# Weight sums of the gate stage computed by VectorE instead of GpSimd, with loads and softmax steps in another order

**Trace summary.** The page is one execution under the profiler, slowest core; times in us unless marked ns, Lnnn a source line. Parts: engine busy times, 40 slices in busy tenths (PEclk is TensorE's granted clock), DMA queues, the critical chain, the costliest instruction groups (busy, mean ns, idle before and its releaser), DMA issues.

```text
span 2132.0 us, 38695 instructions
## 1 busy us (share of the span) xinstructions
PE 2068.9 (97%) x13575; PEld 1968.3 (92%) x13575; DVE 1059.7 (50%) x2627; ACT 685.1 (32%) x2276; POOL 425.8 (20%) x517
## 2 busy tenths in 40 slices
PE   5999999999999999999999999999989989999999
PEld 3889999999999999999999999999989988998897
DVE  3544333334444344444432345366668867666664
ACT  4643333333333333333354111143343342110010
POOL 2222112111111111111111655421223200000000
PEclk9999999999999999999999999999999999999999
DMA  9755775664645646455343665578897476444441
GB/s 346 259 173 186 223 216 187 207 205 152 196 157 183 196 152 188 153 175 175 101 118 104 194 202 184 185 208 206 223 273 178 130 219 237 164 145 135 150 132 61
DMA packets 292925, 387.96 MB, mean 182 GB/s; under 512 B 26213, under 2 KB 251829, under 8 KB 291342
## 3 DMA queue, kind: packets, MB, share of 16 engines
q1 hardware_dynamic: 237945, 343.48, 51.9%
q10 hardware_dynamic: 54812, 42.33, 6.9%
HBM read 277.54 MB, written 196.40 MB: 222 GB/s over the span
## 4 chain that ended last, share of the span: by engine, by line
PE 86%; DVE 5%; issue 2%; DMA 2%; ACT 2%; SPq 2%; POOL 2%; ACTq 0%; DVEq 0%; POOLq 0%
PE a_pp L1106 13%; PE a_pp L1104 13%; PE a_pp L1105 13%; PE g_bank L1104 4%; PE pp L1104 4%; PE pp L1106 4%; PE pp L1105 4%; PE g_bank L1105 3%; PE g_bank L1106 3%; PE c_py L1104 3%; PE c_py L1106 3%; PE c_py L1105 3%; PE c_pa L1105 2%; PE c_pa L1106 2%; PE c_pa L1104 2%
## 5 line engine op out<-in xcount | busy, mean ns | idle before, releaser
L1104 PE MATMUL a_pp<-a_wH,hH 128*128 128x384 f32 x1520 | 527.9, 347 | 5.8 <-DVE qkv L1746 5.2
L1106 PE MATMUL a_pp<-a_wH,hL 128*128 128x384 f32 x1520 | 515.4, 339 | 0.0
L1105 PE MATMUL a_pp<-a_wL,hH 128*128 128x384 f32 x1520 | 513.8, 338 | 0.0
L1532 POOL TENSOR_TENSOR a_rs<-a_ms,a_mhalf 128x2 f32<-128x2 f32 (+1 forms) x204 | 140.6, 689 | 839.6 <-DVE a_ms L1735 839.6
L1104 PEld LDWEIGHTS a_pp<-a_wH,hH 128*128 128x128 f32 x1520 | 286.5, 189 | 9.7 <-ACT qkv L1630 4.4
L1735 DVE TENSOR_SCALAR a_ms<-a_ss 128x2 f32<-128x2 f32 (+1 forms) x204 | 34.5, 169 | 522.9 <-ACT a_junk L1624 522.8
L1105 PEld LDWEIGHTS a_pp<-a_wL,hH 128*128 128x128 f32 x1520 | 286.8, 189 | 0.0
L1106 PEld LDWEIGHTS a_pp<-a_wH,hL 128*128 128x128 f32 x1520 | 285.9, 188 | 0.0
L1624 ACT ACTIVATE a_junk<-a_pp 128x128 f32<-128x128 f32 x384 | 106.4, 277 | 543.4 <-PE a_pp L1106 537.2
L1104 PE MATMUL g_bank<-hH,aH 128*128 128x258 f32 x896 | 256.3, 286 | 10.9 <-DVE hL L690 3.4
L1105 PE MATMUL g_bank<-hL,aH 128*128 128x258 f32 x896 | 254.2, 284 | 0.0
(11 more groups left out here) (290 smaller groups left out, 3984.8 us busy)
## 6 DMA issues: line engine op xcount, KB each, us to landing
out_dram<-in_state_kv_w_dram SPq DMA_DIRECT2D x64, 1023.5 KB, 5.8
qkv_dram<-qkv SPq DMA_DIRECT2D x192, 192.0 KB, 2.1
qkv_in<-qkv_dram SPq DMA_DIRECT2D x192, 192.0 KB, 2.6
a_wst<-in_w_in_dram SPq DMA_DIRECT2D x38, 512.0 KB, 7.1
gl<-gT_dram SPq DMA_DIRECT2D x64, 264.0 KB, 4.1
gT_dram<-out ACTq DMA_DIRECT2D x64, 257.0 KB, 7.3
w<-in_w_in_dram SPq DMA_DIRECT2D x64, 256.0 KB, 5.5
out_dram<-in_state_kv_w_dram SPq DMA_DIRECT2D x8, 2044.0 KB, 11.8
```

The lines of the kernel that those rows point to most:

```text
L1104: nc.tensor.matmul(out, sH, mH, start=(i == 0), stop=False)
L1105: nc.tensor.matmul(out, sH, mL, start=False, stop=False)
L1106: last = nc.tensor.matmul(out, sL, mH, start=False, stop=(i == len(terms) - 1))
L1532: nc.gpsimd.tensor_tensor(rs[0:rows, s % 2, :], ms[0:rows, s % 2, :], mhalf[0:rows, :], ALU.pow).then_inc(powered, 1)
```

**Old kernel.**

| | before |
|---|---|
| median of 3 runs | 2133.79 us (2131.77 to 2134.61) |
| the profiled execution | 2133.79 us, its span 2132.0 us |
| granted TensorE clock, mean | 0.996 |
| busy: TensorE / VectorE / ScalarE / GpSimd | 97% / 50% / 32% / 20% of the span |
| chain that ended last | 86% TensorE, 5% VectorE, 2% DMA, 2% ScalarE, 2% GpSimd |
| gate stage (products of `g_bank`) | 1396.4 to about 1751 us |

**Reference program.**

```python
proj = h @ w_in                      # h: 2056 x 1024; the last 2048 columns are g_a and g_b
...
s = jnp.einsum('bshe,bsjhe->bshj', q, kg)      # dilated_attn_sample: scores against the carried keys
lse = jax.nn.logsumexp(s, axis=-1)
p = jnp.exp(s - lse[..., None])
o = jnp.einsum('bshj,bsjhe->bshe', p, vg)
...
ya = (a * jax.nn.silu(z_a)) @ w_a_out
yb = (p * jax.nn.silu(z_b)) @ w_b_out
m = jax.nn.sigmoid(g_a) * ya + jax.nn.sigmoid(g_b) * yb
return x + gate[:, None] * (m @ w_out)
```

**Modification.** GpSimd's `weight_sums` moves to VectorE: the sums of stage 0 ahead of the first low parts, those of stage s+1 behind the third product (i == 2) of stage s. The loads of the weights of stages 2 and 15 are issued later in SyncE's program (for stage 2 behind the keys of sample 1 and a copy, for stage 15 behind the two loads of `ol`), three of the four blocks of stage 9 earlier. In stage 8 the maximum and the exponentials come one product earlier (behind product 4), the scaling of the probabilities one product earlier (behind product 6 of stage 8); the transposes of the probabilities come at product 1 of stage 9 instead of 3. The transposes of the sample rows in stage 13 come at product 5 instead of 6. In the last stage the third piece of output weights and the low part of the attention rows change places.

```diff
--- before.py
+++ after.py
@@ -373,8 +373,8 @@
                         sp.wait_ge(made_ready, unit * 4 + n + 1)
                         sp.dma_start(comb_dram[p, which, :, k, :], made[buf][:, :]).then_inc(made_stored, 16)
 
-                def keys(b, groups=range(GROUPS)):
-                    for g in groups:
+                def keys(b):
+                    for g in range(GROUPS):
                         if b:
                             sp.wait_ge(scored, (b - 1) * GROUPS + g + 1)
                         sp.dma_start(kt[g][:, :], carried(g, b, 0)).then_inc(k_landed[g], 16)
@@ -453,15 +453,9 @@
                 def stage(branch_inputs, gates, load_weights):
 
                     for s in range(GS):
-                        if s == 0:
-                            keys(1, (0,))
-                            gate_weights(2, range(3))
-                            keys(1, (1,))
-                            gate_weights(2, (3,))
-                            keys(1, (2,))
-                        if s + 1 < GS and s not in (0, 1, GP, GP + 6):
+                        if s + 1 < GS and s not in (0, GP):
                             gate_weights(s + 1)
-                        if 0 < s < NS - 1:
+                        if s + 1 < NS:
                             keys(s + 1)
                         if s < NS - 1 or s == GP + 2:
                             shifted_copy(sp, v, 0, min(s, NS - 1), bulk)
@@ -473,8 +467,10 @@
                             sp.dma_start(scn[:, :], snew_dram.rearrange("b h g -> (b h) g")).then_inc(snew_moved, 16)
                         if s == GP - 1:
                             for i in range(1, NP):
+                                if i == 5:
+                                    gate_weights(GP + 1, range(3))
                                 if i == 6:
-                                    gate_weights(GP + 1)
+                                    gate_weights(GP + 1, (3,))
                                 sp.wait_ge(g_done, NP * s + i)
                                 install(1, i)
                         if s == GP:
@@ -491,7 +487,6 @@
                         for b in {GP + 2: (2, 3), GP + 3: (4, 5), GP + 4: (6, 7)}.get(s, ()):
                             values(b)
                         if s == GP + 5:
-                            gate_weights(s + 2)
                             sp.wait_ge(aTs_ready, 1)
                             sp.wait_ge(late, 48)
                             for i in range(2):
@@ -557,18 +552,6 @@
                     chained(nc.gpsimd.tensor_tensor(c, hi(K2, 0), b, ALU.subtract))
                     nc.gpsimd.tensor_tensor(c, c, lo(K2, 0), ALU.add).then_inc(made_ready, 1)
 
-                def weight_sums(s):
-
-                    pool.wait_ge(g_landed, 64 * (s + 1))
-                    if s:
-                        pool.wait_ge(g_lo, NP * s)
-                    nc.gpsimd.tensor_tensor(w4[:, 4, :, :], w4[:, 2, :, :], w4[:, 3, :, :], ALU.add).then_inc(g_sum, 1)
-                    pool.wait_ge(g_sum, 4 * s + 1)
-                    nc.gpsimd.tensor_tensor(w4[:, 2, :, :], w4[:, 0, :, :], w4[:, 2, :, :], ALU.subtract).then_inc(g_sum, 1)
-                    nc.gpsimd.tensor_tensor(w4[:, 5, :, :], w4[:, 4, :, :], w4[:, 0, :, :], ALU.subtract).then_inc(g_sum, 1)
-                    pool.wait_ge(g_sum, 4 * s + 3)
-                    nc.gpsimd.tensor_tensor(w4[:, 6, :, :], w4[:, 1, :, :], w4[:, 5, :, :], ALU.subtract).then_inc(g_sum, 1)
-
                 pool.sem_inc(w_hi, 2)
                 for n in range(2, NF):
                     token_sums(n - 2)
@@ -578,8 +561,6 @@
                         for x in at["done_late"]:
                             pool.sem_clear(x)
                     split_hi(n, n % 2)
-                for s in range(GS):
-                    weight_sums(s)
                 m["gpsimd"](pool)
 
             @block.vector
@@ -716,6 +697,19 @@
                         dve.wait_ge(dve_saw, SUMS * s + 5)
                         nc.vector.tensor_tensor(out_2(3), here, u4, ALU.add).then_inc(dve_saw, 1)
 
+                def weight_sums(s):
+
+                    dve.wait_ge(g_landed, 64 * (s + 1))
+                    if s:
+                        dve.wait_ge(g_lo, NP * s)
+                    nc.vector.tensor_tensor(w4[:, 4, :, :], w4[:, 2, :, :], w4[:, 3, :, :], ALU.add).then_inc(g_sum, 1)
+                    dve.wait_ge(g_sum, 4 * s + 1)
+                    nc.vector.tensor_tensor(w4[:, 2, :, :], w4[:, 0, :, :], w4[:, 2, :, :], ALU.subtract).then_inc(g_sum, 1)
+                    nc.vector.tensor_tensor(w4[:, 5, :, :], w4[:, 4, :, :], w4[:, 0, :, :], ALU.subtract).then_inc(g_sum, 1)
+                    dve.wait_ge(g_sum, 4 * s + 3)
+                    nc.vector.tensor_tensor(w4[:, 6, :, :], w4[:, 1, :, :], w4[:, 5, :, :], ALU.subtract).then_inc(g_sum, 1)
+
+                weight_sums(0)
                 for i in (1, 3, 4):
                     token_lo(0, i)
                 for i in range(NP):
@@ -741,11 +735,13 @@
                                 token_lo(0, 5)
                             if s == GP and i < 3:
                                 token_lo(1, 3 + i)
+                            if i == 2 and s + 1 < GS:
+                                weight_sums(s + 1)
                             for n in READY_AT.get(i, ()) if s + 1 < GS else ():
                                 weight_lo(s + 1, n)
                             if s == GP - 1 and i == 5:
                                 token_lo(1, 1)
-                            if s == GP and i == 5:
+                            if s == GP and i == 4:
                                 dve.wait_ge(turned, SCORES_TURNED)
                                 dve.wait_ge(snew_moved, 32)
                                 chained(nc.vector.tensor_copy(scr[:, :], ppool[0][0:BH, 0:GROUPS * P]))
@@ -753,13 +749,13 @@
                                 chained(nc.vector.tensor_reduce(st[:, 1:2], scn[:, :], AX.X, ALU.max))
                                 chained(nc.vector.tensor_tensor(st[:, 5:6], st[:, 0:1], st[:, 1:2], ALU.max))
                                 nc.vector.tensor_scalar(st[:, 2:3], st[:, 5:6], -1.0, None, ALU.mult).then_inc(max_ready, 1)
-                            if s == GP + 1 and i == 0:
+                            if s == GP and i == 6:
                                 dve.wait_ge(dexp, 2)
                                 chained(nc.vector.tensor_tensor(st[:, 6:7], st[:, 3:4], st[:, 4:5], ALU.add))
                                 chained(nc.vector.reciprocal(st[:, 7:8], st[:, 6:7]))
                                 nc.vector.tensor_scalar(pcr[:, :], pcr[:, :], st[:, 7:8], None, ALU.mult).then_inc(p_ready, 1)
                                 nc.vector.tensor_scalar(pcn[:, :], pcn[:, :], st[:, 7:8], None, ALU.mult).then_inc(p_ready, 1)
-                            if s == GP + 1 and i == 4:
+                            if s == GP + 1 and i == 1:
                                 dve.wait_ge(turned, WEIGHTS_TURNED)
                                 nc.vector.tensor_copy(pT[:, :, :].rearrange("p g n -> p (g n)"), ppool[1][:, 0:GROUPS * BH]).then_inc(pT_ready, 1)
                                 dve.wait_ge(pT_ready, 1)
@@ -785,7 +781,7 @@
                                 nc.vector.tensor_tensor(a_new, a_new, a_odd, ALU.add).then_inc(a_rows, 1)
                             if s == GP + 5 and i == 4:
                                 weights_lo(0)
-                            if s == GP + 5 and i == 6:
+                            if s == GP + 5 and i == 5:
                                 dve.wait_ge(turned, NEW_TURNED)
                                 dve.wait_ge(zs_in, 16)
                                 nc.vector.tensor_tensor(aTs[:, :, :], ppool[0][:, 0:BH].rearrange("p (h b) -> p h b", b=NS), zs[:, :, :],
@@ -812,9 +808,9 @@
                                     gate_a(1)
                                     weights_lo(1)
                                 if i == 4:
+                                    weights_lo(2)
+                                if i == 5:
                                     attention_lo()
-                                if i == 5:
-                                    weights_lo(2)
                                 if i == 6:
                                     weights_lo(3)
                 m["vector"](dve, stage)
@@ -927,8 +923,8 @@
                                 if i == 3:
                                     weights_hi(1)
                                 if i == 4:
+                                    weights_hi(2)
                                     attention_hi()
-                                    weights_hi(2)
                                 if i == 6:
                                     weights_hi(3)
                 m["scalar"](act, stage)
@@ -1037,14 +1033,14 @@
                                 for g in range(GROUPS):
                                     last = nc.tensor.transpose(ppool[0][0:BH, g * P:(g + 1) * P], sc[:, g, :], ident[:, :])
```

(4 more changed lines are left out.)

**Predicted.** TensorE was taken as the bound, idle only 17.4 of 368.6 us around the gates. Regular stages gave nothing; -1, +1, +1 and +1 us made +2 us, forecast as 2135.5 us (2130 to 2142), within 0.2% at 0.70.

**After the run.** Run time went up by 0.66%.

| | before | after |
|---|---|---|
| median | 2134.2 us (2131.77 to 2136.4, 4 runs) | 2147.76 us (2146.47 to 2150.95, 4 runs) |
| ratio, 95% interval | | 1.0066 (1.0048 to 1.0084) |
| profiled execution's span | 2132.0 us | 2145.2 us |
| first gate product starts | 1396.4 us | 1398.5 us |
| from there to the first product of the combination | 355.2 us | 366.5 us |

The kernel became 0.66% slower. Of the 13.2 us between the two spans, 11.3 lie in the gate stretch. The 2.1 us ahead of it are in code that the change leaves alone but for the first sums. In the first 53 us the granted clock was 0.97 in the profile before and 0.84 in the one after; over all profiles of this study the first gate product starts between 1396.4 and 1398.5 us.

A forecast was written before the change was run, and what follows sets the result against it.

The forecast's parts named there:

- four terms: Single places in the gate stages: stage 8 -1 us, stage 1 +1 us, stage 13 +1 us, stage 14 +1 us.
- That the sums cost nothing in regular stages: Regular gate stages: about 2.5 us of sums a stage mostly fill VectorE's idle time, so these stages give nothing.
- The second reason: VectorE operations take 1.67 instead of 0.69 us while GpSimd works; this falls away and pays for the sums.
- list of single places: Gate stages 8, 1, 13 and 14, the only places where the forecast saw time won or lost.
- TensorE tolerates a lag of two products: Gate stages: TensorE bears a lag of about two products, 6.4 us, so the regular stages give nothing.
- A late load of the last weights costs 1 us: Stage 14: weights of 15 come some 4 us later behind 1.6 MB of loads and hold VectorE mid-stage: +1 us.
- The strongest way to be slower: Stages 1, 8, 14: late loads hold VectorE beyond two products, each costing TensorE 3 us, 2142 us; slower by over 0.2%: 0.21.
- the sign of stage 8: Stage 8: shorter sum chain could end 2.5 us sooner, the later fifth token region may give it back: -1 us.
- Stage 1, +1 us: Stage 1: keys that held VectorE 4.1 us come sooner, but it now waits for stage 2's weights behind a copy: +1 us.
- The sample transposes of stage 13 a product earlier, +1 us: Stage 13: sample transposes stand one product earlier, about a microsecond short: +1 us.

**Why the prediction was wrong.**

The prediction said 2135.5 us (2130 to 2142), no clear change; measured was a loss of 0.66%, 2147.76 us. Its four terms gave +2 us, so by its own sum 2135.8 us. In what follows a product is 24 matmuls of TensorE into a pair of PSUM banks, and seven products make one of the 16 gate stages, 0 to 15.

**The main cause** is two placements, not the move of the sums. First, TensorE's transposes of the decode probabilities were put at product 1 of gate stage 9, where the scaled probabilities aren't ready: TensorE waits 5.6 us, then runs at a granted clock of 0.50 for 4 us, and the stage takes 28.3 instead of 20.6 us. With these transposes alone put back, stage 9 takes 20.6 us and the kernel 2139.79 us, a loss of 0.44% instead of 0.66% against the kernel before in the same series. Second, the weights of the last stage are issued behind SyncE's wait of 24.5 us for the sample rows and behind the loads of 1.6 MB of attention rows: VectorE stands 4.5 us for them, and the rows that TensorE transposes at the start of stage 15 come late, so that TensorE waits 4.7 us for them. With this load alone put back stages 14 and 15 take 46.1 instead of 52.3 us and the kernel 2140.75 us, a loss of 0.42% (either loss is known to about 0.15%, so the stage times are the sharper measure). With the transposes and all of stages 13 to 15 put back, the kernel is as fast as before (ratio 1.0003, 0.9994 to 1.0013).

**That the sums cost nothing in regular stages** was right. It was said that VectorE has idle time for 2.5 us of sums and gets back what GpSimd's work had slowed. Stages 3 to 7 took 20.1 us and 10 to 12 took 22.4 us in every kernel. The second reason holds in part: in stages 10 to 12 VectorE additions fell from 1666 to 693 ns and paid for most of the sums, while in stages 3 to 7 nothing was paid back, VectorE was busy 2.5 us longer in each, and idle time alone absorbed it. The sums alone on VectorE gave a ratio of 0.9995 (0.9985 to 1.0004).

**The step that failed first is an omission.** The prediction's list of single places had no term for stage 9, so this stage was put at nothing; it cost 7.7 us. The change moves VectorE's scaling one product earlier and TensorE's transposes two products earlier, so the slack between them shrinks by a product. In the profile before, the scaled probabilities were ready at 1597.1 us, and product 1 of stage 9 began near 1594.8 (1591.9 plus one product of 2.86): TensorE would already have stood about 2.3 us. The rows are VectorE's scaling and TensorE's transposes before, then the transposes after:

```profile
1596.69 0.41 DVE L760 TENSOR_SCALAR pcr<-pcr,st 32x384 f32<-32x384 f32 x1
...
1600.62 0.37 PE L1043 MATMUL ppool<-ident,pcr 32*128 32x32 f32 x3
```

```profile
1601.87 0.53 PE L1039 MATMUL ppool<-ident,pcr 32*128 32x32 f32 x3 [5.56 <-DVE pcr L756]
```

In the changed kernel stage 8 is also 3.9 us shorter for TensorE, so it arrives earlier. VectorE's chain of token parts, low parts, maximum and scaling is hardly shorter: counted from the start of stage 8, the probabilities are ready after 33.8 us instead of 34.3. So 2.3 us and 3.9 us less 0.5 us make about the 5.6 us of the stall, and most of what stage 8 gained is handed to stage 9.

**"TensorE tolerates a lag of two products"** was said for all places. It speaks of the ring of PSUM banks, where a product waits only for the bank of the third product before it; in stages 3 to 7, where TensorE's program has nothing else, no stall appeared. It doesn't hold where its program has a transpose of something that VectorE has just made: there the lag counts in full from that point. The two longest stalls are of this kind: the probabilities in stage 9 (5.6 us) and the attention rows in stage 15 (4.7 us).

**A late load of the last weights costs 1 us** was mis-sized. That they would hold VectorE in stage 14 for about 4 us was right (4.5). Stage 14 itself grew by 1.1 us, as said; the larger share came one stage later, at the transposes of the attention rows. The measured worth of this load is 6.2 us. Against the kernel before only 3.3 us of it are seen in stages 14 and 15, since the sums on VectorE alone made stage 15 3.6 us shorter (VectorE no longer waits 3.0 us in stage 14 for high parts behind GpSimd's sums), a gain that the prediction put at nothing.

**The strongest way to be slower** (stages 1, 8 and 14 each cost 3 us, 2142 us) had about the size of the loss in stage 1 (3.8) and in 14 with 15 (3.3), and the sign of stage 8 wrong: it became 3.9 us shorter, where -1 us had been forecast. Of these 3.0 us come with the sums alone.

**Stage 1, +1 us**: measured +3.8. It was right that the wait for keys would become one for weights (6.4 us). But the order of the loads is little of it: with the old order of the loads of the stage 2 weights, stages 1 and 2 together fell only from 48.7 to 47.4 us, VectorE waited 4.1 us for keys again, and the kernel stayed 0.69% slower; with the sums alone in the old kernel the two stages took 48.0, against 44.9 before. VectorE now does in line what GpSimd did beside it just where it has been waiting.

**The sample transposes of stage 13 a product earlier, +1 us**: right, 24.0 instead of 22.9 us, with a wait of 1.0 us.

**The clock** was not priced at all. A stall of 5.6 us cost 7.7 us, since product 1 behind it took 4.8 instead of 2.87 us. The Trainium skill, page "TensorE: Matmul & The Clock Gate", section "HAM oscillation — how this bites in real kernels", tells of the same: matmuls behind a long wait for data start at the lower clock. The trace agrees (clock 0.50 from 1602 to 1606 us, and again from 1742 to 1746 us behind the wait for the attention rows).

What stays open: with the sums alone, the profiled gate stretch was 4.2 us shorter (351.0 against 355.2 us), but the timed runs show no difference beyond their interval. One profile of each kernel can't tell whether the 4 us are real; the profiled execution of the kernel before (2133.79 us) is itself 2.8 us above the median measured beside the experiments, and the start of the stretch alone differs by up to 2.1 us between profiles.

**What to carry to other kernels.**

List every place where TensorE's own program consumes something another engine makes (a transpose, a small matmul), and check its slack apart from the pipeline's: slack of the ring of PSUM banks doesn't help there, and a stage that gets faster ahead of it makes the wait longer. When work moves onto an in-order engine, its waits move too: look at when its data land, and follow the delay to the next stage's consumer instead of pricing it where it arises. Count a stall of TensorE of several microseconds with the slow matmuls behind it.

**What the runs showed of the hardware.**

Fp32 additions of 128x512 with both operands in SBUF took 1666 ns on VectorE beside GpSimd's additions and 693 ns without them; additions that read one operand from PSUM took 0.68 us beside them. GpSimd took 5.3 us for the four sums in stages where VectorE ran nothing of this kind beside them, and up to 7.5 us (1618.02 to 1625.52) where it did; VectorE took 2.7 us.

Behind waits of 5.6 and 4.7 us TensorE ran at a granted clock of 0.50 for about 4 us, 20 matmuls of 258 columns instead of 33.
